# Input projection of a hybrid recurrent layer: affine steps two steps later, input differences on GpSimd

### What is the reference?

```python
def mixer(h, w_in, b_in, f_bias, conv_w, A_log, dt_bias, lb, out_norm, w_out, st):
    ...
    z = (h @ w_in + b_in).astype(F32)
    mq, mk, mv, mo, mi, mf, gqkv, gg, gb, ga, hq, hf, hi, hg = split_cols(z)
    ...
    xc = jnp.concatenate([buf0.astype(F32), gqkv], axis=1)
    conv = jax.nn.silu(sum(cw[j] * xc[:, j:j + L] for j in range(CONV_W)))
    gq, gk, gv = jnp.split(conv, 3, axis=-1)
    gq = l2norm(heads(gq, G_HEADS)) * HEAD_DIM ** -0.5
    gk = l2norm(heads(gk, G_HEADS))
    ...
    yg = head_rmsnorm(hgd, out_norm[M_W:M_W + G_W]) * jax.nn.silu(gg)
    lf = jnp.logaddexp(jnp.log(lb), jnp.log1p(-lb) + jax.nn.log_sigmoid(hf))
    kk = (1.0 - lb) * jax.nn.sigmoid(-hf)
```

### What was edited?

In the projection alone: the affine steps move from steps 0 and 1 of the next unit to steps 2 and 3, and the pieces that read their result move after them; the four head sums of a unit move from steps 4, 6 of one unit and 1, 3 of the next to 6 and 1, 3, 5, with their squares, logarithms and roots moved too, and the second half of a norm ends one unit later. GpSimd makes the four differences of input quarters for the next token group, one at the head of its turn in each of the units of rank 10 to 13, where VectorE made them in ranks 9 and 10, and its stores stand in another order. The constants of the forget gate are made after the last step of unit 0 and no longer before its first.

```diff
@@ gpsimd @@
+            def difference(b, j):
+                to, a, c = DIFFERENCES[j]
+                for i in ((0, 1), (2,), (), (3,))[j]:
+                    pool.wait_ge(x_in[i], 16 * b)
+                if j >= 2:
+                    pool.wait_ge(diffs, 4 * b - 4 + 2 * j - 3)
+                pool.tensor_tensor(xp[:, to], xp[:, a], xp[:, c], ALU.subtract).then_inc(diffs, 1)
+
             for m in range(1, UNITS + 5):
+                if m < UNITS and has_next(m) and 10 <= rank(m) < 14:
+                    difference(group(m) + 1, rank(m) - 10)
+                store_done(m - 4, 0, CHUNK_NORMED)
...
+                store_done(m - 2, 0, CHUNK_GATED)
+                store_done(m - 2, 1, CHUNK_GATED)
+                store_done(m - 4, 1, CHUNK_NORMED)
+                store_done(m - 2, 0, CHUNK_VALUE)
+                store_row(m - 1, 0)
+                store_row(m - 1, 1)
+                store_done(m - 2, 1, CHUNK_VALUE)
@@ tensor @@
-                    if is_in(n - 2, 0, CHUNK_NORMED) and i in (4, 6):
-                        head_sums(n - 2, 0, i // 6)
-                    if is_in(n - 3, 0, CHUNK_NORMED) and i in (1, 3):
-                        head_sums(n - 3, 1, i // 3)
+                    if is_in(n - 2, 0, CHUNK_NORMED) and i == 6:
+                        head_sums(n - 2, 0, 0)
+                    if is_in(n - 3, 0, CHUNK_NORMED) and i in (1, 3, 5):
+                        head_sums(n - 3, *((0, 1), (1, 0), (1, 1))[i // 2])
@@ scalar @@
-                if 0 <= n < UNITS and i < 2 and chunk_of(n, i) is not None:
-                    affine(n, i)
+                if i in (2, 3) and 0 <= n < UNITS and chunk_of(n, i - 2) is not None:
+                    affine(n, i - 2)
                 for r in range(2):
-                    if is_in(n, r, CHUNK_GATED) and i == (3, 4)[r]:
+                    if is_in(n, r, CHUNK_GATED) and i == (4, 6)[r]:
                         gate_sigmoid(n, r)
-                    if is_in(n, r, CHUNK_FORGET) and i == 2:
+                    if is_in(n, r, CHUNK_FORGET) and i == 4:
                         forget_sigmoid(n, r)
-                    if is_in(n, r, CHUNK_FORGET) and i == (3, 4)[r]:
+                    if is_in(n, r, CHUNK_FORGET) and i == 5:
                         if r == 0:
                             act.preload_act_table_set(LN_EXP)
                         forget_soft(n, r)
-                if is_in(n, 0, CHUNK_CONV) and i == 5:
-                    conv_sigmoid(n, 0)
                 n = m - 2
-                if is_in(n, 1, CHUNK_CONV) and i == 1:
-                    conv_sigmoid(n, 1)
-                if is_in(n, 0, CHUNK_NORMED):
-                    if i in (2, 4):
-                        conv_square(n, i // 4)
-                    if i == 4:
-                        act.preload_act_table_set(LN_EXP)
-                    if i == 6:
-                        norm_log(n, 0, 0)
+                for r in range(2):
+                    if is_in(n, r, CHUNK_CONV) and i == (0, 2)[r]:
+                        conv_sigmoid(n, r)
+                if is_in(n, 0, CHUNK_NORMED) and i in (4, 6):
+                    conv_square(n, i // 6)
                 n = m - 3
                 if is_in(n, 0, CHUNK_NORMED):
-                    if i in (0, 2, 4):
-                        norm_log(n, *((0, 1), (1, 0), (1, 1))[i // 2])
-                    if i in (3, 5):
-                        norm_root(n, i // 5)
+                    if i == 0:
+                        act.preload_act_table_set(LN_EXP)
+                    if i in (0, 2, 4, 6):
+                        norm_log(n, i // 4, i // 2 % 2)
+                    if i == 3:
+                        norm_root(n, 0)
+                if is_in(m - 4, 0, CHUNK_NORMED) and i == 0:
+                    norm_root(m - 4, 1)
@@ vector @@
-                    if is_in(n, r, CHUNK_CONV) and i == (1, 3)[r]:
+                    if is_in(n, r, CHUNK_CONV) and i == (3, 5)[r]:
                         conv_taps(n, r)
-                    if is_in(n, r, CHUNK_GATED) and i == (1, 2)[r]:
+                    if is_in(n, r, CHUNK_GATED) and i == (3, 4)[r]:
                         gate_scale(n, r)
...
-                    if is_in(m - 2, r, CHUNK_CONV) and i == (0, 2)[r]:
+                    if is_in(m - 2, r, CHUNK_CONV) and i == (2, 4)[r]:
                         conv_silu(m - 2, r)
-                    if is_in(m - 3, r, CHUNK_NORMED) and i == (5, 6)[r]:
-                        scale_norm(m - 3, r)
+                if is_in(m - 3, 0, CHUNK_NORMED) and i == 5:
+                    scale_norm(m - 3, 0)
+                if is_in(m - 4, 1, CHUNK_NORMED) and i == 2:
+                    scale_norm(m - 4, 1)
...
-                    if n < UNITS and subtracts(n, i) is not None:
-                        difference(group(n) + 1, subtracts(n, i))
+                    if n == 0 and i == PRODUCTS - 1:
+                        dve.memset(share[:], 0.0).then_inc(cst, 1)
...
```

More of the change, by code:

```diff
@@ L454, in project_in @@
         loads_block = lambda n: has_next(n) and rank(n) == 8
-        subtracts = lambda n, i: {(9, 5): 0, (10, 0): 1, (10, 2): 2, (10, 4): 3}.get((rank(n), i)) if has_next(n) else None
         is_single = lambda n: IN_PAIRS[rank(n)][1] is None
@@ L573, in store, with store_done, store_row @@
                     pool.dma_start(d["z_s"][:, dst, :], src[:, L(n):GRP_T]).then_inc(sem, 16)
+            def store_done(n, r, chunks):
+                if is_in(n, r, chunks):
+                    pool.wait_ge(done[r], user(n, r) + 1)
+                    store(n, r, chunk_of(n, r) - 1, ra_of(n, r), ra_out[user(n, r) % 2][r])
+            def store_row(n, r):
+                if is_in(n, r, [C_GATE]):
+                    pool.wait_ge(row[r], rows(n + 1, r))
+                    pool.dma_start(d["gz"][:, group(n) * GRP_T:(group(n) + 1) * GRP_T], zr(n, r)[0:4 * MH]
+                                   ).then_inc(z_out[n % 2][r], 16)
+                elif is_in(n, r, CHUNK_RAW):
+                    pool.wait_ge(row[r], rows(n + 1, r))
+                    store(n, r, chunk_of(n, r) - 1, zr(n, r), z_out[n % 2][r])
@@ L576, in _ @@
                 for r in range(2):
[L577 to L580, removed]
+                    if is_in(m - 2, r, CHUNK_FORGET):
+                        pool.wait_ge(kept[r], before(m - 2, r, CHUNK_FORGET) + 1)
+                        store(m - 2, r, R_HG0 + 2 * r + 1, ra_of(m - 2, r), ra_out[user(m - 2, r) % 2][r])
@@ L581, in _ @@
                 for r in range(2):
[L582 to L607, removed]
+                    if is_in(m - 2, r, CHUNK_FORGET):
+                        pool.wait_ge(done[r], user(m - 2, r) + 1)
+                        store(m - 2, r, R_HG0 + 2 * r, rb[:, r], rb_out[r])
+                store_done(m - 2, 0, CHUNK_GATED)
@@ L759, in _ @@
                 split_x(0, i)
[L760 to L764, removed]
+            for n in range(UNITS + 4):
                 for i in range(PRODUCTS):
@@ L774, in _ @@
                         split_x(group(n) + 1, i)
+                    if n == 0 and i == PRODUCTS - 1:
+                        act.wait_ge(cst, CSTS)
+                        act.activation(lb[:, 1, :], lb[:, 0, :], ACT.Exp).then_inc(lb_exp, 1)
+                        act.wait_ge(lb_left, 1)
+                        act.activation(lb[:, 3, :], lb[:, 2, :], ACT.Ln).then_inc(lb_exp, 1)
                     after(n, i)
@@ L796, in sums_of @@
                 dve.tensor_tensor(m[:, WS4], m[:, W12], m[:, WS2], ALU.subtract).then_inc(sums, 1)
[L798 to L804, removed]
             def split_w(n, i):
@@ L907, in after @@
                 for r in range(2):
-                    if is_in(n, r, CHUNK_CONV) and i == (1, 3)[r]:
+                    if is_in(n, r, CHUNK_CONV) and i == (3, 5)[r]:
                         conv_taps(n, r)
-                    if is_in(n, r, CHUNK_GATED) and i == (1, 2)[r]:
+                    if is_in(n, r, CHUNK_GATED) and i == (3, 4)[r]:
                         gate_scale(n, r)
-                    if is_in(n, r, CHUNK_GATED) and i == (5, 6)[r]:
-                        gate(n, r)
-                    if is_in(n, r, CHUNK_FORGET) and i == (1, 2)[r]:
+                    if is_in(n, r, CHUNK_FORGET) and i == (3, 4)[r]:
                         forget_least(n, r)
-                    if is_in(n, r, CHUNK_FORGET) and i == 3:
+                    if is_in(n, r, CHUNK_FORGET) and i == 5:
                         forget_keep(n, r)
-                    if is_in(n, r, CHUNK_FORGET) and i == (5, 6)[r]:
+                    if is_in(n, r, CHUNK_FORGET) and i == 6:
                         forget_scan(n, r)
-                    if is_in(m - 2, r, CHUNK_CONV) and i == (0, 2)[r]:
+                if is_in(n, 0, CHUNK_GATED) and i == 6:
+                    gate(n, 0)
+                if is_in(m - 2, 1, CHUNK_GATED) and i == 0:
+                    gate(m - 2, 1)
+                for r in range(2):
+                    if is_in(m - 2, r, CHUNK_CONV) and i == (2, 4)[r]:
```

(32 more changed lines are left out.)

### Where does the old version spend its time?

How to read it: one execution, slowest core, us unless ns; L and a number is a source line. 1 busy time by engine, 2 the same in 40 slices (tenths; PEclk the granted TensorE clock), 3 DMA queues, 4 the chain that set the end, 5 groups by cost and what they waited for, 6 DMA issues and landing times. The chain is left out here.

```text
span 3402.6 us, 60590 instructions
## 1 busy us (share of the span) xinstructions
PE 3035.9 (89%) x22297; PEld 2880.5 (85%) x22297; DVE 2640.8 (78%) x4678; ACT 1746.9 (51%) x2996; POOL 867.0 (25%) x1040
## 2 busy tenths in 40 slices
PE   6789899999469999999568969999999999999996
PEld 5789889889358888888456859998999999999996
DVE  5889879879368888888555668889886788767887
ACT  4555656656145555455104445554366745566552
POOL 1012112112166666566200001111221122111121
PEclk8899999999789999999668989999999999999998
DMA  8465656545632222221305646667987688876794
GB/s 300 139 202 176 196 178 193 172 149 163 231 138 94 94 94 94 87 89 47 109 13 188 215 138 221 235 237 210 246 240 258 215 273 228 239 249 223 232 258 143
DMA packets 313313, 613.11 MB, mean 180 GB/s; under 512 B 43458, under 2 KB 136824, under 8 KB 308924
## 3 DMA queue, kind: packets, MB, share of 16 engines
q1 hardware_dynamic: 264220, 488.14, 44.1%
q0 software_dynamic: 46944, 103.33, 10.9%
q10 hardware_dynamic: 1856, 17.77, 1.3%
HBM read 412.40 MB, written 196.72 MB: 179 GB/s over the span
## 5 line engine op out<-in xcount | busy, mean ns | idle before, releaser
L3245 PE MATMUL ff_ps<-ff_x_hi,ff_w_hi 128*128 128x352 f32 x2688 | 874.0, 325 | 33.0 <-DVE ff_x_lo L3378 29.4
L3247 PE MATMUL ff_ps<-ff_x_hi,ff_w_lo 128*128 128x352 f32 x2688 | 867.7, 323 | 0.0
L3246 PE MATMUL ff_ps<-ff_x_lo,ff_w_hi 128*128 128x352 f32 x2688 | 865.1, 322 | 0.0
L3287 ACT ACTIVATE ff_w_hi<-ff_wp 128x512 fp32r<-128x512 f32 x672 | 417.9, 628 | 471.2 <-PE ff_ps L3247 440.5
L3374 DVE TENSOR_TENSOR ff_w_lo<-ff_wp,ff_w_hi 128x512 fp32r<-128x512 f32 x672 | 459.2, 686 | 112.8 <-ACT ff_w_hi L3287 108.7
L3245 PEld LDWEIGHTS ff_ps<-ff_x_hi,ff_w_hi 128*128 128x128 f32 x2688 | 506.3, 188 | 39.3 <-issue 34.8
L3246 PEld LDWEIGHTS ff_ps<-ff_x_lo,ff_w_hi 128*128 128x128 f32 x2688 | 509.1, 189 | 0.0
L3247 PEld LDWEIGHTS ff_ps<-ff_x_hi,ff_w_lo 128*128 128x128 f32 x2688 | 507.0, 189 | 0.0
L629 PE MATMUL pin_ps<-pin_x_hi,pin_w_hi 128*128 128x352 f32 x1392 | 467.4, 336 | 29.5 <-DVE pin_x_lo L812 14.9
L631 PE MATMUL pin_ps<-pin_x_hi,pin_w_lo 128*128 128x352 f32 x1392 | 453.5, 326 | 0.0
L630 PE MATMUL pin_ps<-pin_x_lo,pin_w_hi 128*128 128x352 f32 x1392 | 452.8, 325 | 0.0
(11 more groups left out here) (573 smaller groups left out, 5704.1 us busy)
## 6 DMA issues: line engine op xcount, KB each, us to landing
ff_wp<-in_w_unit SPq DMA_DIRECT2D x320, 256.0 KB, 4.1
ff_wp<-tmp_w_sums SPq DMA_DIRECT2D x256, 256.0 KB, 4.5
in_wp<-in_w_in SPq DMA_DIRECT2D x166, 256.0 KB, 3.4
tmp_f<-ff_st POOLq DMA_DIRECT2D x192, 176.0 KB, 3.8
xp<-tmp_f SPq DMA_DIRECT2D x48, 704.0 KB, 9.1
in_wp<-tmp_w_sums_in SPq DMA_DIRECT2D x128, 256.0 KB, 3.5
tmp_yo<-ff_st POOLq DMA_DIRECT2D x176, 176.0 KB, 5.7
tmp_w_sums<-ff_wp SPq DMA_DIRECT2D x32, 768.0 KB, 6.2
```

Of the source, the lines that this page charges most:

```text
L3245: pe.matmul(dst, wh, xh, start=(k == 0), stop=False)
L3246: pe.matmul(dst, wh, xl, start=False, stop=False)
L3247: mm = pe.matmul(dst, wl, xh, start=False, stop=(k == KH - 1))
L3287: act.activation(w_hi[:, i], wp[:, n % 2, W_OF[i]], ACT.Copy).then_inc(whi_ready, 1)
```

### What were the times without the change?

| | |
|---|---|
| time, median of 3 runs | 3394.71 us (3393.44 to 3398.43) |
| the profiled execution: time, span | 3404.34 us, 3402.6 us |
| busy share of the span: TensorE, VectorE, ScalarE, GpSimd | 89%, 78%, 51%, 25% |
| the projection's matmuls: first and last start | 90.0 us, 865.2 us |
| head-sum matmuls in it | 72 |

### What happened to the run time?

The edit hardly moved the run time (+0.3%).

The changed kernel takes 3402.89 us, median of 12 runs, against 3391.61 us for the kernel before in 12 runs on the same chip: ratio 1.003, 95% interval 1.0018 to 1.0043. It is slower by about 11 us; 3362 us was forecast, with a range of 3346 to 3384 us. One of the twelve runs of the changed kernel took 9425.28 us and is left out of the ratio.

The account below looks back on a forecast made before the run. TensorE was taken to set the pace in the input projection; about 28 us of head-sum waits, 3 us of clock and 2 us of constants and differences sum to about 33 us, giving 3362 us, range 3346 to 3384 us.

Parts of the forecast that it names:

- 28 us from TensorE's waits before the head sums: Input projection, nine units with normalised convolution chunks: about 40 us of TensorE idle before head sums, about 28 us removed.
- 3 us from a better clock: Projection's first and middle stretches, at clocks of 0.96 and 0.99: fewer gaps give perhaps 3 us more.
- 2 us from the constants and from the differences taken off VectorE: Constants leaving the start and eight differences leaving VectorE, 12.9 us in all, mostly beside TensorE's work: gain 2 us.
- The step that failed: Head sums at least one step behind their logarithm: 1 to 1.5 us stall left per unit, 9 to 14 us.
- The premise: Input projection: TensorE sets the pace, busy 716.8 us and idle 61.2 us over 778 us.
- Affine steps no longer waiting: ScalarE's 74.1 us idle before affine steps, 65.0 us of it on VectorE's last combination, would no longer occur.
- The constants after unit 0: Constants moved out of the projection's start: booked with the eight differences at 2 us together.
- The other side's scenario: z buffers freed late stall ScalarE and starve TensorE, some 15 us more than is won, 3410 us; slower 0.05.

### Why was the prediction wrong?

**The sum and what came of it.** The forecast was 33 us less: 28 us from TensorE's waits before the head sums, 3 us from a better clock, 2 us from the constants and from the differences taken off VectorE. The kernel took 3402.89 us instead of 3391.61 us, and the projection's stage, from its first to its last product, grew from 775.1 to 783.9 us, 41.8 us off the forecast. GpSimd's differences make 11.2 us of that. The other 30.6 us are gains that did not come: all of the change but the differences shortens the stage by 2.4 us, not by 33 us.

**The main cause of the loss: GpSimd's differences hold VectorE.** The prediction booked the eight differences as 12.9 us taken off VectorE, worth part of 2 us, and put no price for GpSimd's side into its sum. On GpSimd one takes 3.24 us instead of 1.62 us, and a weight split that meets it is done only 0.56 us after the difference ends, in 3.2 to 4.6 us instead of 0.69 us. The 341 weight splits of the stage take 258.4 us instead of 232.4 us: VectorE loses twice what it was relieved of. With the differences put back on VectorE alone, the stage shrinks by 11.2 us and the kernel takes 3390.23 us (0.9995 of before); with the differences on GpSimd as the only change, the stage grows by 14.6 us and the kernel takes 3402.37 us (1.0039). With the differences on VectorE and GpSimd kept as long by fills that read nothing from SBUF, no split is held and the holes described next do not come back. So the held instruction, and not GpSimd's late stores, makes the holes. In time that kernel took 3395.53 us, 1.0019 of its own before (1.0006 to 1.0032), so GpSimd's lateness may have a smaller price of its own; its stage is 0.9 us longer than before, and what the rest is stays open.

**Why TensorE feels it.** TensorE multiplies the weights that VectorE has split one unit earlier. Rank is a unit's place among the 17 of its token group, counted from 0. In the units of rank 11 to 13 VectorE is busy nearly throughout, 31.62 of 32 us around the second rank 13 unit of the changed kernel. There the split weights are at the shortest ready 0.15 to 0.45 us ahead in the changed kernel, and 0.15 to 2.8 us with the differences on VectorE. Two holds within 13 us empty that lead, and each of the two rank 13 units with differences takes 6 us longer than before; the third token group has no next one, no differences, and no hole there. Moving the differences to ranks 4 to 7, and the loads of their input with them, only moved the loss to other work of VectorE, the input of the head sums' squares (3400.13 us).

**The step that failed: 28 us out of the head sums' 40 us.** The prediction held that ScalarE is late for the head sums because affine steps stop it, and that affine steps two steps later and one step more between logarithm and head sum would leave only 9 to 14 us of the waits. The premise, that TensorE sets the pace, stood: with the head sums left out the kernel took 3318.0 us and the stage 70.9 us less, so TensorE's holes there cost their full length and some clock beside it. But the change hardly removes them. With the differences back on VectorE and all other moves in place, TensorE waits 20.8 us for squares and 18.6 us for logarithms, 39.4 us together; before it was 15.9 and 23.9 us, 39.8 us together. In the whole change it is 19.2 and 17.7 us. The holes around the sums (distances between neighbouring products across a head sum, less the usual 0.159 us) went from 61.3 to 56.8 us with the whole change and 59.1 us without its differences.

The squares' wait could not go: VectorE's product, ScalarE's square and the first head sum all moved by two steps, so their distance is the same. ScalarE, no longer stopped at the affine steps, is stopped at the squares instead, until VectorE has made the product. The row of the square, before and after (busy, mean ns, idle before with its releaser):

```profile
L713 ACT ACTIVATE pin_rb<-pin_ra 128x704 f32<-128x704 f32 x18 | 14.0, 780 | 2.5 <-DVE pin_ra L857 2.5
```

```profile
L720 ACT ACTIVATE pin_rb<-pin_ra 128x704 f32<-128x704 f32 x18 | 14.2, 790 | 25.8 <-DVE pin_ra L855 25.6
```

And a step of 2.0 us is too short for ScalarE's chain in front of the first logarithm, which the following rows of the changed kernel's ScalarE show for one unit (start, duration; idle before, with its releaser):

```profile
420.09 0.79 ACT L720 ACTIVATE pin_rb<-pin_ra 128x704 f32<-128x704 f32 x1 [1.66 <-DVE pin_ra L855]
420.79 0.45 ACT L771 ACTIVATE pin_z<-pin_ps 128x352 f32<-128x352 f32 x1
421.13 0.62 ACT L680 ACTIVATE pin_w_hi<-in_wp 128x512 fp32r<-128x512 f32 x1
421.77 1.28 ACT L754 ACT_TABLE_LOAD   x1
423.07 0.56 ACT L725 ACTIVATE pin_rb<-pin_ps,cols 128x352 f32<-128x352 f32 x1
```

The second square waits for VectorE, and then copy, split, table load and logarithm stand in a row; TensorE's next head sum starts at 423.76 us after 1.61 us idle. The prediction counted the table load but not the late square in front of it.

**The 3 us from a better clock** did not come either: the two stretches that ran at a granted clock of 0.96 and 0.99 ran at 0.95 and 0.98 after the change.

**Affine steps no longer waiting: true, and of no visible worth.** ScalarE's idle time before them fell from 74.1 to 14.9 us (the 65.0 us that the forecast put on VectorE's last combination stood on the last but one), but its idle time before the squares rose by 23.3 us and the head sums waited as before. Weight splits are made a unit ahead, so only a part of ScalarE's waits can reach TensorE; how much of them did was not measured.

**The constants after unit 0: about as booked.** The first unit takes 20.2 us instead of 22.7 us, and 20.2 to 20.5 us in every kernel with the constants moved, 22.7 us in every one without: 2.2 to 2.5 us. That is as much as the 2.4 us by which all of the change but the differences shortens the stage (775.1 to 772.7 us). The differences then add 11.2 us (to 783.9 us). So the rest of the moves, taken together, shows no gain; which of them gives and which takes was not tried apart, and in times that sum is within the measurement (0.9982 to 1.0007).

**The other side's scenario,** late z buffers that stall ScalarE and starve TensorE of weights at 3410 us, was given 5%. Its first half came true. The convolution taps, which read a z buffer, moved back with the affine steps, and ScalarE's copy of a product into that buffer waits 34.2 us in all for the last tap, where no such wait stood before; it is 18.4 us with the differences on VectorE. The two longest, 10.05 and 9.96 us, stand in the two rank 13 units. TensorE did starve there, but its waits ended with VectorE's own split, which had come late behind the held one and the taps without any idle time of VectorE. ScalarE's row, then TensorE's, in the second of these units:

```profile
577.38 0.46 ACT L771 ACTIVATE pin_z<-pin_ps 128x352 f32<-128x352 f32 x1 [9.96 <-DVE pin_ra L834]
```

```profile
578.45 0.40 PE L636 MATMUL pin_ps<-pin_x_hi,pin_w_hi 128*128 128x352 f32 x1 [2.73 <-DVE pin_w_lo L806]
```

So the late buffers there were VectorE's lateness again, and not GpSimd's stores: ScalarE's waits for a store that frees such a buffer only went from 11.9 to 14.7 us. What the smaller stalls cost was not measured.

### What carries over to other kernels?

An elementwise instruction handed to GpSimd is not taken off VectorE if what VectorE runs beside it can be held: here instructions with two operands in SBUF and a plain copy were held, one with an operand in PSUM was not. Price the move at GpSimd's duration on VectorE too, here 3.24 us for 1.62 us saved. Before a piece is moved by steps, measure the distance of each pair of waiting instructions before and after; where all members of a chain move together, its waits stay, and an engine relieved of one wait may only run into the next one. And look for the stretch where the pacing engine's supplier has no lead: there a hold of 3 us goes straight to TensorE, and moving it elsewhere helps only if nothing TensorE waits for hangs on the held engine there either.

### What did the runs show of the hardware?

In the changed kernel each of the eight held weight splits ends 0.56 us after GpSimd's difference, also the six that began up to 0.78 us before it by their records. In each of the three kernels with differences on GpSimd, every one of the eight differences held exactly one VectorE instruction: 21 weight splits, a tap, a product of two SBUF operands and a copy with a single one (4.68 us instead of 0.17 us). A VectorE instruction with one operand in PSUM was not held. The Trainium skill, "SBUF — State Buffer", section "Who interferes with whom", lets issue order decide who is blocked. By the recorded starts VectorE lost every time, whichever came first; the records do not show when either engine was granted access. The rows of VectorE, then GpSimd, for one difference of the changed kernel (start, duration):

```profile
519.26 0.52 DVE L960 TENSOR_TENSOR pin_z<-pin_z,pin_ps 128x352 f32<-128x352 f32 x1
519.70 3.22 DVE L806 TENSOR_TENSOR pin_w_lo<-in_wp,pin_w_hi 128x512 fp32r<-128x512 f32 x1
522.84 0.51 DVE L962 TENSOR_TENSOR pin_z<-pin_z,pin_ps 128x352 f32<-128x352 f32 x1
```

```profile
519.14 3.22 POOL L594 TENSOR_TENSOR in_xp<-in_xp 128x1408 f32<-128x1408 f32 x1
```

The combination that reads PSUM (L960) ran in its usual 0.52 us beside GpSimd, and the split behind it waited.
